# Decoder step: sample values as f32r products with high and low parts, a selected exponential issued earlier, and a compressed block moved three tiles ahead

## The diff under test

It has five parts.

1. Sample values in f32r. After a sample's keys are turned, `v_high(b)` has ScalarE write V's high part (window, then selected) over the K half of the same rows, and VectorE then writes the low part over V itself. Probabilities are stored as 112 columns: high parts in 0 to 47, zeros, low parts in 64 to 111 (ScalarE writes high, VectorE low). `values` becomes 24 f32r products of 256 columns (12 chunks by high and low V) and 3 float32 products of 256 columns for the compressed and new rows.
2. `turn_sums` becomes a float32 product with `fold`, which adds the high and low rows. Once before the rounds VectorE clears the gap columns and builds `fold`.
3. On ScalarE the selected exponential no longer stands behind a key copy: the wait for `s_scored` and all the next sample's copies come after it and after the move of the sums. On VectorE all copies of the next keys come after the selected probabilities are scaled.
4. VectorE's low parts of V stand between the window maximum and the selected maximum.
5. In the prompt's attention each compressed block moves three items ahead: into the last three memory tiles for group 0, between the two branches of the last row tile of the group before for the others.

```diff
@@ nsa_att
+            mem_items = items[-3:]
+            del items[-3:]
+            block_item(0)
+            items.extend(mem_items)
+            for x in (jobs, outs):
+                x[-1]["due"] += 1
...
+                        if g + 1 < NG and i == NQT - 1 and br == 0:
+                            block_item(g + 1)
@@ act_prep
-                act.wait_ge(*after(ub, "scored", first_item(g - 1)))
+                act.wait_ge(*after(ub, "scored", first_item(g - 1) + 1))
@@ pe_stage4, values
-                for pr in range(2):
-                    c, vc = 24 * pr, slice(256 + P * pr, 256 + P * pr + P)
-                    terms = [(pt_s[:, s, c:c + 24], slc[b % 3][:, s, vc]) for s in range(8)]
...
+                pe.wait_ge(s_v_lo, b + 1)
+                for c, parts in enumerate(chunks):
+                    for x, v in enumerate(parts):
+                        nc.tensor.matmul(ps[0:112, 7, at:at + 256], pt_s[:, c, :], v, start=c == 0 and x == 0, stop=False,
+                                         skip_group_check=True)
+                terms = [(small["pgt"][0:NCS, b, :], vc_s[0:NCS, b, :])]
+                terms += [(pt_n[:, br, :], v_bank[0:SAMP, NQT, br, :]) for br in range(2)]
@@ probs_copy (new, for groups 6 and 7 of a sample)
+            if who == "act":
+                ins = nc.scalar.activation(hi, src, ACT.Copy)
...
+                nc.vector.tensor_tensor(lo, src, hi.bitcast(F32), ALU.subtract).then_inc(s_pt_lo, 1)
@@ act_stage4
+            def v_high(b):
+                act.wait_ge(s_turned, s_group(b, 5) + 1)
+                for raw, hi, _ in (win_v(b), slc_v(b)):
+                    nc.scalar.activation(hi, raw, ACT.Copy).then_inc(s_v_hi, 1)
...
-                act.wait_ge(s_scored, 2 * b + 2)
-                s_copy(act, "act", b + 1, range(1))
                 act.wait_ge(s_max, 2 * b + 2)
...
                     move_sums(b - 1)
-                s_copy(act, "act", b + 1, range(1, 3))
-                s_copy(act, "act", b + 1, range(3, 6))
+                act.wait_ge(s_scored, 2 * b + 2)
+                s_copy(act, "act", b + 1, range(6))
                 s_copy(act, "act", b, range(6, 8))
+                v_high(b + 1)
@@ dve_stage4
+                for x, (raw, hi, lo) in enumerate((win_v(b), slc_v(b))):
+                    dve.wait_ge(s_v_hi, 2 * b + x + 1)
+                    ins = nc.vector.tensor_tensor(lo, raw, hi.bitcast(F32), ALU.subtract)
+                ins.then_inc(s_v_lo, 1)
                 dve.wait_ge(s_scored, 2 * b + 2)
...
-                s_copy(dve, "dve", b + 1, range(2))
```

More of the change, by code:

```diff
@@ L1276, in pe_att @@
                     else:
-                        for t in range(j["tiles"]):
-                            wait_copied(pe, att, sm, events_before(att, j["due"] - t))
+                        for t in range(len(items)):
+                            if not items[t]["block"] and items[t]["job"] == done:
+                                wait_copied(pe, att, sm, events_before(att, t))
                         pt = pt_place(att, done)
@@ L2095, in build @@
         km_b = region(walt, 7168, 2, MEM)
-        sums_s = region(walt, 5376, 2, 256, parts=24)
+        sums_s = region(walt, 5376, 2, 256, parts=112)
         mkv_b_in = sem("mkv_b_in")
@@ L2105, in nsa_att, with events, block_item @@
             tile_jobs = len(jobs)
+            blocks = {}
+            def events():
+                return sum(4 if u["block"] else 1 for u in items)
+            def block_item(g):
+                gates = strided(gm[:, 0, 9 * g:9 * g + 1], (292, NQT), (3, GQ))
+                older = blocks.get(g - 1)
+                blocks[g] = {"event": events(), "job": 0}
+                items.append({"block": True, "group": g, "q": qs[g % 2], "k": kcs[:, g, :, :], "gate": gates,
+                              "free_at": older["job"] + 1 if older else 0, "turned": older["event"] + 4 if older else 0})
+            mem_items = items[-3:]
[4 more added lines that the diff above has]
+                x[-1]["due"] += 1
             for g in range(NG):
                 e, pr = g % 2, g // 2
[L2108 to L2112, removed]
+                blocks[g]["job"] = len(jobs)
                 for i in range(NQT):
@@ L2213, in build, with v_parts, slc_v, win_v @@
         slc_rows = w["cache_slc_kv"].rearrange("n (a s) c h d -> (n a) (s c h d)", s=8)
+        def v_parts(place, rows, n):
+            raw, split = (x.rearrange("p (s x) -> p s x", s=n) for x in (place, rows[:, :]))
+            return raw[:, :, 256:512], split[:, :, 0:256], split[:, :, 256:512]
+        def slc_v(b):
+            return v_parts(slc_places[b % 3], slc_r[b % 3], 8)
+        def win_v(b):
+            return v_parts(win[b % 3].rearrange("p s x -> p (s x)"), win_r[b % 3], 4)
         def pool_stage4(pool):
@@ L2319, in bank_wait @@
                     pe.wait_ge(s_read_a if reader == "act" else s_read_d, v)
+                    probs = [b for b in range(NB) if s_group(b, 6) == n - 3]
+                    if probs:
+                        pe.wait_ge(s_pt_lo, probs[0] + 1)
             def score(b):
@@ L2403, in s_copy @@
                 n = s_group(b, x)
-                if s_reader(n)[0] != who:
+                if x < 6 and s_reader(n)[0] != who:
                     continue
```

57 lines of the change are left out of this document (40 added, 17 removed).

## The program it belongs to

```python
s_cmp = einsum('bqgrd,bngd->bgrqn', qg, kv_cmp[:, :, 0]) * scale
p_cmp = masked_softmax(s_cmp, m_cmp)
o_cmp = einsum('bgrqn,bngd->bqgrd', p_cmp, kv_cmp[:, :, 1])
...
s_sel = einsum('bqgrd,bgqkd->bgrqk', qg, sel[..., 0, :]) * scale
p_sel = masked_softmax(s_sel, m_sel)
o_sel = einsum('bgrqk,bgqkd->bqgrd', p_sel, sel[..., 1, :])
...
p_win = masked_softmax(einsum(..., qg, win_kv[:, :, 0]) * scale, m_win)
o_win = einsum('bgrqk,bkgd->bqgrd', p_win, win_kv[:, :, 1])
o = g[..., 0, :] * o_cmp + g[..., 1, :] * o_sel + g[..., 2, :] * o_win
```

## The kernel as it stood

| | |
|---|---|
| median of 3 runs | 2015.55 us (2013.89 to 2022.38) |
| the profiled execution's own time | 2018.79 us |
| its span, first to last instruction | 2017.0 us |
| busy PE / PEld / DVE / ACT / POOL | 90% / 77% / 36% / 32% / 23% |
| TensorE clock granted, mean | 0.945 |
| chain that ended last | PE 79%, DVE 9%, ACT 4%, issue 3% |

### Its profile

The page is one execution under the profiler, slowest core; times in us unless marked ns, Lnnn a source line. Parts: engine busy times, 40 slices in busy tenths (PEclk is TensorE's granted clock), DMA queues, the critical chain, the costliest instruction groups (busy, mean ns, idle before and its releaser), DMA issues.

```text
span 2017.0 us, 30872 instructions
## 1 busy us (share of the span) xinstructions
PE 1818.7 (90%) x12488; PEld 1545.8 (77%) x12488; DVE 727.2 (36%) x1409; ACT 639.1 (32%) x1213; POOL 456.3 (23%) x517
## 2 busy tenths in 40 slices
PE   2999997779999999999998898878888999999997
PEld 2555896359899999999997655444446899999996
DVE  2223414424522222244112434344443542223325
ACT  2223323323532133133223322244443353113312
POOL 0000023616510011233204100132232641001124
PEclk9999998689999999999999889777899999999999
DMA  8231321612223223323306443200001223322331
GB/s 268 98 131 42 111 88 44 218 51 65 82 85 84 84 84 89 97 65 102 114 13 179 164 181 126 52 11 11 12 1 42 81 69 101 84 84 84 84 84 45
DMA packets 147972, 176.94 MB, mean 88 GB/s; under 512 B 6221, under 2 KB 139481, under 8 KB 144889
## 3 DMA queue, kind: packets, MB, share of 16 engines
q1 hardware_dynamic: 138568, 113.24, 19.2%
q0 software_dynamic: 9296, 62.21, 8.7%
HBM read 166.61 MB, written 15.05 MB: 90 GB/s over the span
## 4 chain that ended last, share of the span: by engine, by line
PE 79%; DVE 9%; ACT 4%; issue 3%; SPq 2%; POOL 1%; DMA 1%; DVEq 0%; ACTq 0%; POOLq 0%; PEldq 0%
PE ps L325 40%; PE ps L306 14%; PE ps L1282 4%; PE ps L486 4%; PE ps L966 3%; PE ps L970 3%; PE ps L1246 2%; PE ps L1266 2%; DVE resid L603 2%; DVE arena L950 1%; SPq L885 1%; PE ps L1275 1%; DVE rstd L452 1%; DVE x_lo L608 1%; DVE w_lo L291 1%
## 5 line engine op out<-in xcount | busy, mean ns | idle before, releaser
L325 PE MATMUL ps<-x_hi,w_hi 128*128 128x272 f32 x1248 | 361.7, 290 | 12.1 <-DVEq L241 6.7
L325 PE MATMUL ps<-x_hi,w_lo 128*128 128x272 f32 x1248 | 360.6, 289 | 0.0
L325 PE MATMUL ps<-x_lo,w_hi 128*128 128x272 f32 x1248 | 360.0, 288 | 0.0
L291 DVE TENSOR_TENSOR w_lo<-w_raw,w_hi 128x2048 fp32r<-128x2048 f32 (+1 forms) x94 | 217.1, 2310 | 208.2 <-ACT w_hi L286 208.0
L325 PE MATMUL ps<-h_lo,w_hi 128*128 128x272 f32 x896 | 258.5, 289 | 0.0
L325 PE MATMUL ps<-h_hi,w_hi 128*128 128x272 f32 x896 | 258.2, 288 | 0.0
L325 PE MATMUL ps<-h_hi,w_lo 128*128 128x272 f32 x896 | 257.6, 287 | 0.0
L325 PEld LDWEIGHTS ps<-x_hi,w_hi 128*128 128x128 f32 x1248 | 236.6, 190 | 14.0 <-DVEq L241 7.4
L325 PEld LDWEIGHTS ps<-x_lo,w_hi 128*128 128x128 f32 x1248 | 236.6, 190 | 0.0
L325 PEld LDWEIGHTS ps<-x_hi,w_lo 128*128 128x128 f32 x1248 | 236.6, 190 | 0.0
L286 ACT ACTIVATE w_hi<-w_raw 128x2048 fp32r<-128x2048 f32 (+1 forms) x94 | 177.7, 1891 | 162.2 <-PE ps L325 159.2
(11 more groups left out here) (387 smaller groups left out, 3307.5 us busy)
## 6 DMA issues: line engine op xcount, KB each, us to landing
w_raw<-in_w_up SPq DMA_DIRECT2D x32, 1024.0 KB, 5.4
w_raw<-in_w_down SPq DMA_DIRECT2D x32, 1024.0 KB, 5.7
out_win_s<-in_cache_win_kv SPq DMA_DIRECT2D x8, 1016.0 KB, 14.8
w_raw<-in_w_in_a SPq DMA_DIRECT2D x7, 1024.0 KB, 5.3
w_raw<-in_w_kv_shared SPq DMA_DIRECT2D x6, 1024.0 KB, 5.0
arena<-in_cache_win_kv POOLq DMA_DIRECT2D x5, 1024.0 KB, 10.1
w_raw<-in_w_mem_kv SPq DMA_DIRECT2D x4, 1024.0 KB, 6.7
w_raw<-in_w_out_a SPq DMA_DIRECT2D x4, 1024.0 KB, 5.0
```

What stands on the lines that cost most here:

```text
L291: nc.vector.tensor_tensor(w_lo[:, par, 0:n], w_raw[:, par, 0:n], w_hi[:, par, 0:n].bitcast(F32), ALU.subtract).then_inc(split_ready, 1)
L325: mm = nc.tensor.matmul(ps[:, bank + half, 0:HALF], lhsT, rhs, start=k == 0 and x == 0, stop=k == nk - 1 and x == 2)
```

## Timing with the edit

The kernel now needs 2.3% less time.

The changed kernel takes 1969.2 us (median of 4 runs, 1965.65 to 1973.96) against 2015.24 before, run beside it: a ratio of 0.977, with a 95% interval of 0.974 to 0.980. That is 46 us gained where 37.4 were forecast, and inside the range. The profiled execution of the changed kernel took 1973.96 us with a span of 1972.2, which is 44.8 less than the span before.

| stretch of the span | before | after | difference | forecast |
|---|---|---|---|---|
| start to the scores of sample 1 | 1142.17 | 1142.87 | +0.7 | +1.4 |
| rounds 1 to 6 | 119.49 | 84.59 | -34.9 | -29.1 |
| round 7 | 25.28 | 22.06 | -3.2 | -4.7 |
| the prompt's attention | 252.8 | 245.2 | -7.6 | -5.0 |
| the rest | 477.25 | 477.49 | +0.2 | 0 |

A forecast was written before the change was run, and what follows sets the result against it. PE's work plus a tail after the values was taken to bound each round. Rounds 1 to 6 -29.1, round 7 -4.7, round 0 +1.4, attention -5.0: -37.4 from 2018.8, 1981.4; median 3.2 lower, 1978 us, range 1963 to 1997.

The forecast's parts named there:

- the wait of 0.2 at key group 4: Samples' rounds: PE waits 0.2 us for VectorE's copy of key group 1, which stands behind the selected scaling.
- I let half of the loss remain, 4 us: Rounds 1 to 6: of 7.9 us lost to PE's lower clock, 4 us stay, with ends 0 and 8.
- rival (c): Rounds and behind the attention's blocks: the clock comes back whole, 1966 us; chance 0.08.
- 1.6 us that it lost: Round 7: the 1.6 us lost to the clock, 0.93 against round 5's 0.99, come back.
- So those waits should go at all four blocks: Prompt's attention: PE's waits behind the blocks, 1.60 and 0.88 us at the first two, vanish; 5 us gained over four.
- three wide tiles: Prompt's attention: tiles now between block and awaited tile; their six value instructions, 2.0 us at lower clock, exceed either wait.
- PE's wait for GpSimd behind the block gone: Prompt's attention: a sign expected in the profile after, that this PE wait has vanished.
- if that ended too, half of 8 us: Prompt's attention: if the 0.52 clock over 8 us behind each block ended, 3.5 us more gain per block.
- its stall stays: Prompt's attention: the split of keys and queries keeps its place against the tiles, and PE's stall there is unchanged.
- (a): Samples' rounds: VectorE becomes the bound, 16.4 us a round, costing 12 us, 1990 us in all; chance 0.17.
- (b): Prompt's attention: the moved block hurts, 12 us instead of -5, 1995 us in all; chance 0.11.
- (d): Steady rounds: the gather becomes the bound, VectorE holding GpSimd off; above 2015 us at about 23 us a load; chance 0.04.

The follow-up runs named there:

- e2: The kernel before with the compressed blocks' move alone: 2008.76 us, ratio 0.997.
- e1: The changed kernel with the compressed blocks back in their old place: 1976.04 us, ratio 0.982.
- e6: The changed kernel with two places in turn for the block's turned probabilities: 1968.51 us, ratio 0.978.
- e5: The changed kernel with one more VectorE instruction of 2.3 us a round, leaving the data as they are: 1988.97 us, ratio 0.988.
- e3: The changed kernel with the selected exponential back behind the first key copy and two VectorE copies ahead of the scaling: 1990.85 us, ratio 0.990.
- e4: The kernel before with the change's new ScalarE and VectorE order alone, values still float32: 1997.54 us, ratio 0.992.

## Looking back

### Why the prediction was right, and where it was off

**The rounds** (-29.1 forecast, -34.9 measured). The steps hold nearly one by one: scores of 5.28, sums, the low parts of V swallowed by VectorE's wait for the selected scores, keys ended at T + 13.2 in both. The values took 4.45 (2.90 and 1.55) where 4.2 were forecast, since a plain product took 0.258 and not "at most 0.24"; the wait of 0.2 at key group 4 did not come, the scaling ending 0.35 earlier than forecast, and the two cancel. The round is 14.15 instead of 14.4 because of what lies behind the keys: 0.97 us to the next scores, 1.2 forecast. That is 1.5 us of the miss of 5.8; another 0.3 is the first of the six, which has no sums to turn (13.84). The term that was mis-sized is the clock: "I let half of the loss remain, 4 us". The granted clock is 1.00 in all six rounds and nothing remained. By the Trainium skill, "TensorE: Matmul & The Clock Gate", part on the HAM clock gate, activity releases the throttle; this trace agrees, PE having no gap in 84.60 us and a clock of 1.00. This much of rival (c) came true, in the rounds.

**Round 7** (-4.7 forecast, -3.2 measured). The two waits listed at 1.6 and 0.8 us were 0.87 each, and the two blocks of values were 0.5 longer together by their plain products. The term that failed is the clock: the "1.6 us that it lost" were given back, and as much was lost again, since the last sample's values ran slower:

```profile
1238.64 0.69 PE L2375 MATMUL ps<-cst,walt 48*128 48x48 f32 x8 [0.87 <-DVE walt L2631]
...
1241.10 3.40 PE L2396 MATMUL ps<-slc_r,pt_r 128*112 128x256 f32 x16 [0.87 <-issue]
```

The 16 selected products take 3.40 us here and 2.12 in the round shown first above (at 1162.38 us). All values of the last sample take 6.1 us instead of 4.45, 1.7 more; the round has a clock of 0.88. The three differences, -0.7, +0.5 and +1.7, are the 1.5 us between 20.5 and 22.06.

**Round 0** lost less than the 1.4 forecast. The start of sample 1's scores is 0.7 later in the table, but profiles of kernels that are alike up to there differ by over 4 us at that point. From the start of one sample's scores to the next, which leaves that out, the round takes 13.21 us before and 13.55 in e2, and 13.81 in the changed kernel, e1 and e6: a loss of 0.3 to 0.6.

**The attention** (-5.0 forecast, -7.6 in the profile, -5.4 and -6.8 by medians). Its reason failed, and that the number held is luck. The step was "So those waits should go at all four blocks". The waits behind blocks of over 0.8 us were 1.60, 0.88 and 1.68 before, and are three times 1.49 after; met at full clock, the old ones are 1.68 and more (e1). The cover of "three wide tiles" was counted in PE's time, while the wait is for VectorE's copy, which stands behind the block's mask, maximum and subtraction in VectorE's list in the new place as in the old (1383.72 to 1386.24, shown above). The sign "PE's wait for GpSimd behind the block gone" came true to the letter only: PE now waits for VectorE there. What paid was the mechanism at one end of the range, "if that ended too, half of 8 us": the low clock behind the last three blocks ended, at 1.00 where it had been 0.52. And "its stall stays" was too mild; the stall at the split grew by 3.2 us.

**The rivals.** (a) VectorE as the bound: not here, and 0.4 us from it (e5). (b) The moved block hurts: refuted, the two pairs with and without it say 5 to 10 us of gain. (c) The clock comes back whole: in the rounds; in the attention only in part, 0.83 to 0.88. (d) The gather as the bound: no DMA ended a wait of PE in rounds 1 to 6. GpSimd's own timeline, after, and in e3:

```profile
1167.26 1.43 POOL L2253 DMA_INDIRECT xalt<-in_cache_slc_kv,rows_s  x1 [12.58 <-PE ps L2401]
```

```profile
1167.26 0.99 POOL L2253 DMA_INDIRECT xalt<-in_cache_slc_kv,rows_s  x1 [14.59 <-PE ps L2401]
```

GpSimd waits over 12 us for the values of the older sample, so its own list is no brake. The load itself has about the 3.3 us to spare that were forecast: the window rows issued at 1182.81 took longest of the five, 11.2 us, and PE came to their keys at 1197.13, 3.1 us after they had landed. With 3.5 us of two-input subtractions a round on VectorE, the loads landed in 8.6 to 9.1 and 9.6 to 11.2 us, where the medians had been 8.6 and 10.1.

### What to carry to other kernels

Where an instruction of one engine needs what another has just been told to make, try it one place later in its own list: here the cost was not the idle engine but the queue behind it (13 to 15 us for one changed index). A step that removes a wait and a step that shortens the work beside it can share the clock that comes back, and then their gains don't add (5 of 40 us here). And before work is moved to cover a wait, look on which engine's list the thing waited for stands: three wide tiles on the waiting engine covered 0.2 us of it here.

### What the runs showed of the hardware

- 24 f32r products of 256 columns take 2.90 us, where six plain float32 instructions of 256 columns take 1.55: 0.121 against 0.258 each. In round 7, below full clock, 16 of the former took 3.40. The six plain ones have 63 or 32 rows, the f32r ones 128.
- GpSimd's issue of the gather takes 1.39 to 1.43 us in four of the changed kernel's rounds and 1.13 in the fifth, and 0.99 in every round of before, e3, e4 and e5. In the changed kernel it runs beside VectorE's scaling of 48x1024 in SBUF (from 1167.09 to 1167.83, the issue from 1167.26); in the others no scaling of that size stands beside it. The landing was 8.6 to 9.1 us, with a median of 8.6 before. The Trainium skill, "SBUF — State Buffer", part on who interferes with whom, says that VectorE in its two-port modes, which such a scaling can take, holds GpSimd off; the rows agree in the direction, at a price of 0.4 us. In e5 a scaling of 48x512 lay inside an issue of 0.99, so not every one counts; there the issue had begun first (1166.74 against 1167.11), in the changed kernel the scaling.
- The same order of the attention had 243.0 to 249.2 us in the profiles of e2, e6, e3, e5 and the changed kernel, at clocks of 0.88 to 0.86, with PE's idle time within 0.8 us. The first block's 24 products took 2.82 us in e2, 4.55 in the changed kernel and 5.28 in e3 and e5. What the block's move is worth was therefore taken from medians.
